# Summing the experts' outputs on TensorE instead of through DRAM

### Which function is being tuned?

```python
e_idx   # the best 2 experts of the best group, per token
gates   # their weights, per token
h = silu(x @ w_gate[e]) * (x @ w_up[e])      # w_gate, w_up: (1024, 512) per expert and layer, f32
y[token] += gate * (h @ w_down[e])           # w_down: (512, 1024)
x = layer_norm(alpha * x + y, g, b)          # then the next layer
```

### What does the change do?

Each pair's outputs stay in SBUF. For each pair VectorE builds a matrix from slots to tokens whose entries are the gates, and TensorE multiplies it with the pair's outputs; the sums of all pairs accumulate in five PSUM banks over the whole stage. The scatter, the loads of `y_rows` and the weighting on VectorE go (the branch for over 64 rows keeps them). To free the banks, gate/up, the transposes and the down product have one bank each where they had two, and the gathered rows are turned in two halves. The down product of expert 0 now comes after gate and up of expert 1. The loads of gate and up of experts 3 and 4 are cut into quarters, each released when the same quarter of expert 0's or 1's product is done. The gather's row numbers are computed first, other row values after. The layer norm's row sum comes out of the additions of the sums to x, and its weights are spread over the partitions during experts 20 to 23.

```diff
         def load_gate_up(layer, e):
             i, u = e // 6, e % 6
             k = slot_of(layer, u)
+            if e in IN_PARTS:
+                for part in range(PARTS):
+                    if part < PARTS - 1:
+                        sp.wait_ge(gu_part, (PARTS - 1) * (len(IN_PARTS) * layer + e - 3) + part + 1)
+                    else:
+                        sp.wait_ge(gu_psum, NE * layer + e - 2)
+                    cs = slice(PC * part, PC * (part + 1))
+                    sp.dma_start(WG[k][:, cs, :], t["w_exp_gate"][layer, e].rearrange("(p c) f -> p c f", c=DC)[:, cs, :]).then_inc(ld_wg[k], 16)
+                    sp.dma_start(WU[k][:, cs, :], t["w_exp_up"][layer, e].rearrange("(p c) f -> p c f", c=DC)[:, cs, :]).then_inc(ld_wu[k], 16)
+                return
...
-            def scatter(q):
-                pool.wait_ge(y_evac, base + 2 * q + 2)
-                pool.indirect_dma_start(
-                    out=yrows_d[layer], out_offset=bass.IndirectOffsetOnAxis(ap=IDXY[:, q:q + 1].bitcast(I32), axis=0),
-                    in_=YP[:, q % NYP, :], in_offset=None,
-                    bounds_check=NROWS - 1, oob_is_err=False).then_inc(st_y[q % NYP], 16)
...
+        def token_sums(layer, q):
+
+            Q = NPAIR * layer + q
+            dve.wait_ge(ix_used, Q + 1)
+            wait(dve, cmb_psum, sums(layer, q - 2, 2))
+            for i, (lo, n) in enumerate(TILES):
+                last = V_.tensor_scalar(OHT[q % 2][:, lo:lo + n], IOTA_PAIR[:, 0:n], TOKS[:, q, i:i + 1], SLOTG[:, q:q + 1],
+                                        ALU.is_equal, ALU.mult)
+            last.then_inc(oht_ready, 1)
...
-                for k in range(2):
-                    dve.wait_ge(ld_y[2 * j + k], 16 * (layer + 1))
-                    V_.scalar_tensor_tensor(x, YG[0:n, 2 * j + k, :], GATE[0:n, 2 * i + k:2 * i + k + 1], x,
-                                            ALU.mult, ALU.add).then_inc(y_used, 1)
-                    dve.wait_ge(y_used, 6 * layer + 2 * j + k + 1)
+                dve.wait_ge(cmb_psum, sums(layer, NPAIR - 1, j))
+                parts = ([bank[b][:, :] for b in SUM_BANKS[i]] if n == 128
+                         else [SMALL_SUM[NS * r:NS * r + NS, :] for r in range(4)])
+                for r, y in enumerate(parts):
+                    w = D // len(parts)
+                    x = X[0:n, i, w * r:w * r + w]
+                    last = V_.tensor_tensor_reduce(x, x, y, 1.0, 0.0, ALU.add, ALU.add, PSUMS[0:n, r:r + 1])
+                link(last)
+                V_.tensor_reduce(LSUM[0:n, i:i + 1], PSUMS[0:n, 0:len(parts)], AX.X, ALU.add).then_inc(y_used, 1)
...
-                nc.scalar.activation(junk, x, ACT.Identity, accum_out=LSUM[0:n, col]).then_inc(ln_part, 1)
...
+            def add_tile(q, i):
+                y, (lo, n) = YP[:, q % NYP, :], TILES[i]
+                first, final = q == 0, q == NPAIR - 1
+                if n == 128:
+                    for half, b in enumerate(SUM_BANKS[i]):
+                        last = mm(bank[b][:, :], OHT[q % 2][:, lo:lo + n], y[:, 512 * half:512 * half + 512], start=first, stop=final)
+                else:
+                    for r in range(4):
+                        last = mm(SMALL_SUM[NS * r:NS * r + NS, :], OHT[q % 2][:, lo:lo + n], y[:, D // 4 * r:D // 4 * (r + 1)],
+                                  start=first, stop=final)
+                last.then_inc(cmb_psum, 1)
...
+            def step(e):
+                E, k, s, v = base + e, e % 2, slot_of(layer, e), e // 2 % 2
+                pe.wait_ge(xg_evac, 2 * (base // 2 + e // 2 + 1))
+                wait(pe, ht_evac, E if e > 1 else base)
+                pe.wait_ge(ld_wg[s], gate_up_loads(layer, e // 6, e % 6))
+                gate_up(XGT[v][:, :, CAP * k:CAP * k + CAP], WG[s], WU[s], gate_up_bank(e),
+                        (ld_wu[s], gate_up_loads(layer, e // 6, e % 6)), gu_part if e + 3 in IN_PARTS else None).then_inc(gu_psum, 1)
+                if e == 0:
+                    find_rows(2)
+                if e == 1:
+                    hidden_turned(0)
+                if e % 2 == 1 and e // 2 + 1 < NPAIR:
+                    gathered(e // 2 + 1, 0)
+                if e > 0:
+                    output(e - 1)
+                if e % 2 == 1 and e // 2 + 1 < NPAIR:
+                    gathered(e // 2 + 1, 1)
+                if e > 0 and e % 2 == 0 and e // 2 + 2 < NPAIR:
                     find_rows(e // 2 + 2)
-                if e % 2 == 1 and e // 2 + 1 < NPAIR:
-                    gathered(e // 2 + 1)
-                if before is not None:
-                    output(*before)
-                pe.wait_ge(h_done, E + 1)
-                wait(pe, ht_evac, E - 1)
-                pe.sem_inc(pe_passed, 1)
-                transpose_h(HID[CAP:2 * CAP, k, :], bank[4 + k]).then_inc(ht_T, 1)
+                if e > 0:
+                    hidden_turned(e)
+                if e >= 2 and e % 2 == 0:
+                    add_pair(e // 2 - 1, STEPS[0:2])
+                if e >= 3 and e % 2 == 1:
+                    add_pair(e // 2 - 1, STEPS[2:3])
+                if e in LN_STEPS:
+                    norm_row(LN_STEPS.index(e))
...
+            for e in range(NE):
+                step(e)
+            output(NE - 1)
+            add_pair(NPAIR - 1, STEPS)
```

More of the change, by code:

```diff
@@ L204, in build_in @@
     XROW = moe(2, D)
+    OHT = [moe(NTOK), HOTS]
+    JUNK = HID.rearrange("p k f -> p (k f)")
     XG = XROW[:, 0, :]
@@ L242, in build_in @@
     dve_own = sem("dve_own")
-    rb_zero, rb_set, tab_psum, tab_sb = (sem(n) for n in ("rb_zero", "rb_set", "tab_psum", "tab_sb"))
+    rb_set, tab_psum, tab_sb = (sem(n) for n in ("rb_set", "tab_psum", "tab_sb"))
     xT_psum, xT_evac, proj_psum, proj_evac = (sem(n) for n in ("xT_psum", "xT_evac", "proj_psum", "proj_evac"))
@@ L265, in build_in @@
     xr_ld = [sem(f"xr_ld{k}") for k in range(2)]
-    st_y = [sem(f"st_y{k}") for k in range(NYP)]
-    ld_y = [sem(f"ld_y{j}") for j in range(6)]
+    ix_used, oht_ready, cmb_psum = sem("ix_used"), sem("oht_ready"), sem("cmb_psum")
     x_alpha, y_used, pe_passed, pool_passed = sem("x_alpha"), sem("y_used"), sem("pe_passed"), sem("pool_passed")
@@ L271, in build_in @@
         sem("cv_" + n) for n in ("in_T", "in", "psum", "h", "u", "z", "lT", "lsb"))
-    more = [{n: sem(f"more{i}_{n}") for n in ("scat", "w", "tok", "gath", "T", "Tevac", "gu", "silu", "h", "hT", "hTe", "dn", "y", "st")} for i in range(DEPTH)]
+    more = [{n: sem(f"more{i}_{n}") for n in ("scat", "w", "tok", "gath", "T", "Tevac", "gu", "silu", "h", "hT", "hTe", "dn", "y", "st", "zero", "yl")} for i in range(DEPTH)]
     def linker(eng, own):
@@ L305, in slot_loads, with gate_up_loads, gate_up_bank, sums @@
         return 16 * (before + 2 * i + u // 3 + 1)
-    def store_count(layer, q):
-        return 16 * (layer * (NPAIR // NYP) + q // NYP + 1)
+    def gate_up_loads(layer, i, u):
+        loads = [(l, e) for l in range(layer + 1) for e in range(NE if l < layer else 6 * i + u + 1)
+                 if slot_of(l, e) == slot_of(layer, u)]
+        return 16 * sum(PARTS if e in IN_PARTS else 1 for l, e in loads)
+    SUM_BANKS = {0: (3, 5), 1: (7, 1)}
+    SMALL_SUM = bank[4][:, 0:D // 4]
+    def gate_up_bank(e):
+        return bank[3 if e == 1 else 2]
+    def sums(layer, pair, j):
+        return 3 * (NPAIR * layer + pair) + j + 1
+    LN_STEPS = (20, 21, 22, 23)
     NPAIR = NE // 2
+    PARTS, IN_PARTS = 4, (3, 4)
+    PC = DC // PARTS
     def row_loads(layer, q):
@@ L429, in experts @@
             load_ln_rows(2 * layer + 1)
+            if layer == 0:
+                sp.dma_start(SCW[0:16, :], t["state_conv"].rearrange("l b w d -> (l b w) d")).then_inc(ld_state, 16)
+                sp.dma_start(SCW[16:19, :], t["conv_w"][0]).then_inc(ld_state, 16)
             load_gate_up(layer, 3)
@@ L447, in experts @@
                 sp.wait_ge(s["st"], 16 * n_more)
+                for j in range(6):
+                    i = STEPS[j // 2]
+                    lo, n = TILES[i]
+                    sp.dma_start(YG[0:n, j, :], token_rows(yrows_d[layer], j % 2, lo, n)).then_inc(s["yl"], 16)
+                sp.wait_ge(s["yl"], 96)
             with sp.Else():
                 sp.nop()
[L451 to L457, removed]
         sp.wait_ge(smp_S, 2)
@@ L617, in experts @@
             with pool.If(full > 0):
+                pool.wait_ge(xg_T, 2 * NPAIR * (layer + 1))
+                nc.gpsimd.memset(XROW[:, 1, :], 0.0).then_inc(s["zero"], 1)
+                pool.wait_ge(s["zero"], 1)
+                for k in range(2):
+                    for lo, n in TILES:
+                        pool.dma_start(token_rows(yrows_d[layer], k, lo, n), XROW[0:n, 1, :]).then_inc(s["scat"], 16)
+                pool.wait_ge(s["scat"], 96)
                 for i, (_, n) in enumerate(TILES):
@@ L804, in experts, with gathered @@
             base = NE * layer
[L805 to L808, removed]
+            def gathered(q, half):
```

(169 more changed lines are left out.)

70 lines of the change are left out of this document (39 added, 31 removed).

### What does the profiler show before the change?

How to read it: one execution, slowest core, us unless ns; L and a number is a source line. 1 busy time by engine, 2 the same in 40 slices (tenths; PEclk the granted TensorE clock), 3 DMA queues, 4 the chain that set the end, 5 groups by cost and what they waited for, 6 DMA issues and landing times.

```text
span 1456.7 us, 14981 instructions
## 1 busy us (share of the span) xinstructions
PE 1287.9 (88%) x5832; PEld 581.2 (40%) x5832; DVE 327.6 (22%) x1087; ACT 258.3 (18%) x569; POOL 120.7 (8%) x168
## 2 busy tenths in 40 slices
PE   8999989899888898988967998989988899899882
PEld 5756545433333333333325774433333333233220
DVE  0052545412111111111004224421111111111004
ACT  1123521211111111111113001021211111111113
POOL 2201210100000001000000000001000100000001
PEclk9999999899999999999988998999999999999996
DMA  7951548599999999999979224549999999999982
GB/s 209 233 190 32 156 145 341 232 394 418 421 420 420 421 420 419 421 420 420 418 269 387 88 101 190 192 186 421 418 423 420 420 422 419 421 420 421 419 336 101
DMA packets 94941, 474.30 MB, mean 326 GB/s; under 512 B 16147, under 2 KB 21827, under 8 KB 78484
## 3 DMA queue, kind: packets, MB, share of 16 engines
q1 hardware_dynamic: 82700, 456.65, 77.9%
q0 software_dynamic: 11104, 13.80, 3.7%
q10 hardware_dynamic: 1064, 2.86, 0.7%
HBM read 474.85 MB, written 22.52 MB: 341 GB/s over the span
## 4 chain that ended last, share of the span: by engine, by line
PE 45%; DMA 38%; SPq 8%; DVE 5%; ACT 1%; issue 1%; POOL 0%; POOLq 0%; ACTq 0%; DVEq 0%
DMA mem<-w_exp_up 35%; PE bank L1615 9%; PE bank L1612 7%; SPq L411 7%; PE bank L1737 7%; PE bank L1331 5%; PE bank L1627 4%; PE bank L1493 4%; PE bank L1278 3%; ACT mem L656 1%; PE bank L1306 1%; DVE mem L1228 1%; PE bank L1563 1%; DMA mem<-w_attn_in 1%; PE bank L1362 1%
## 5 line engine op out<-in xcount | busy, mean ns | idle before, releaser
L1615 PE MATMUL bank<-mem 128*64 128x512 f32 x1024 | 494.4, 639 | 87.6 <-DMA mem<-w_exp_up 87.6
L1612 PE MATMUL bank<-mem 128*64 128x512 f32 x1024 | 504.2, 642 | 3.0 <-ACT mem L656 3.0
L1615 PEld LDWEIGHTS bank<-mem 128*64 128x64 f32 x1024 | 144.9, 147 | 348.6 <-issue 219.0
L656 ACT COPY mem<-bank 64x512 f32<-64x512 f32 (+7 forms) x351 | 168.9, 503 | 543.8 <-PE bank L1627 194.5
L1627 PE MATMUL bank<-mem 128*64 128x512 f32 x1024 | 240.3, 601 | 2.1 <-DVE mem L1200 2.1
L1195 DVE TENSOR_TENSOR mem<-mem,bank 64x512 f32<-64x512 f32 x64 | 44.2, 691 | 608.4 <-ACT mem L659 608.4
L1612 PEld LDWEIGHTS bank<-mem 128*64 128x64 f32 x1024 | 141.1, 147 | 74.0 <-issue 65.1
L659 ACT ACTIVATE mem<-bank 64x512 f32<-64x512 f32 x64 | 37.7, 589 | 585.0 <-PE bank L1615 585.0
L1278 PE MATMUL bank<-mem 128*128 128x128 f32 (+4 forms) x790 | 108.4, 268 | 20.6 <-ACT mem L656 4.7
L1278 PEld LDWEIGHTS bank<-mem 128*128 128x128 f32 (+4 forms) x790 | 80.3, 156 | 114.7 <-issue 97.9
L1627 PEld LDWEIGHTS bank<-mem 128*64 128x64 f32 x1024 | 70.3, 137 | 120.9 <-issue 114.5
(11 more groups left out here) (190 smaller groups left out, 637.5 us busy)
## 6 DMA issues: line engine op xcount, KB each, us to landing
mem<-w_exp_gate SPq DMA_DIRECT2D x64, 2048.0 KB, 32.4
mem<-w_exp_up SPq DMA_DIRECT2D x64, 2048.0 KB, 31.4
mem<-w_exp_down SPq DMA_DIRECT2D x64, 2048.0 KB, 35.3
mem<-w_conv_in SPq DMA_DIRECT2D x6, 2048.0 KB, 19.1
mem<-w_attn_in SPq DMA_DIRECT2D x5, 2048.0 KB, 17.1
mem<-w_attn_out SPq DMA_DIRECT2D x1, 4096.0 KB, 16.4
mem<-cache_k_a SPq DMA_DIRECT2D x16, 256.0 KB, 2.6
mem<-y_rows SPq DMA_DIRECT2D x8, 512.0 KB, 5.9
```

The lines of the kernel that those rows point to most:

```text
L656: return nc.scalar.copy(out, in_)
L1612: mm(out[0:CAP, :], x[:, c, :], wg[:, c, :], start=c == 0, stop=c == DC - 1)
L1615: last = mm(out[CAP:2 * CAP, :], x[:, c, :], wu[:, c, :], start=c == 0, stop=c == DC - 1)
```

### What were the times without the change?

| | |
|---|---|
| median of 3 runs | 1452.91 us (1450.96 to 1454.89) |
| the profiled execution | 1458.39 us, span 1456.7 us |
| busy share of the span | PE 88%, DVE 22%, ACT 18%, POOL 8% |
| moved by DMA | 474.3 MB, mean 326 GB/s |
| chain that ended last | PE 45%, DMA 38% (loads of w_exp_up 35%), DMA queue 8%, DVE 5% |
| TensorE idle before w_exp_up products | 87.6 us |

### What happened to the run time?

New time over old: 0.9665, so faster.

| | before | after |
|---|---|---|
| median | 1451.93 us (4 runs, 1450.03 to 1454.89) | 1403.73 us (4 runs, 1402.48 to 1410.27) |
| ratio | | 0.9665, 95% interval 0.9636 to 0.9693 |
| profiled execution, span | 1456.7 us | 1400.7 us |
| moved by DMA | 474.3 MB | 464.9 MB |

A forecast was written before the change was run, and what follows sets the result against it. It took the weights' DMA, 15.3 us an expert, to set the pace from expert 5 to stage end. Gains of 12 + 8 + 13 = 33 us, plus a few for conv weights, gave 1417 us, range 1402 to 1433.

The forecast's parts named there:

- the start of the stream of weights: Start of each expert stage: refills in quarters some 5 us sooner, expert 1 moved ahead, less a new gap; 6 us per layer.
- the scatters: Expert stages: the scatters' 2.36 MB per layer leave a full DMA, worth up to 5.6 us, 4 taken.
- the tails: After the last down product: scatter, loading of y_rows and one row-sum pass go; 8 and 7 us gained in layers 0, 1.
- The new products on TensorE are hidden: Expert 5 to stage end: added products cost 2.1 us per expert, making TensorE 14.5, under the weights' 15.3.
- the slow starts would go with the waits: Long stretch of the expert stage: TensorE's granted clock of 0.95 shows slow starts after waits, which vanish as the waits go.
- TensorE at half clock sets the pace: Expert stages: added products at half clock, 16.6 us an expert, 73 us lost against 33 gained, 1493 us; slower 0.05.
- Less 1 us a layer for products put before the last down product: End of each expert stage: products put before the last down product take 1 us each off the tails' gain.
- A few us where the conv weights arrive sooner: Where the conv weights arrive: sooner arrival adds a few us to the summed gain of 33.

### Why was the prediction right, and which terms were mis-sized?

The forecast was 1417 us with a range of 1402 to 1433; 1403.73 was measured, 1.7 us inside the range's lower end. The mechanism was right, and the gain of 48.2 us was a third larger than the 36 forecast: the start of the stream of weights, the scatters and the tails all gave more than their terms in the sum, the scatters most of all.

The main cause is in two halves. The round trip through DRAM ended each tail (the time from an expert stage's last down product to the convolution or to the end): with the sums out of PSUM the tails took 17.9 and 19.0 us where they took 28.1 and 28.0, together 19.2 us. This half is read from the two traces; no run puts the round trip back at the end of a stage. And the expert stages, which follow the stream of weights at 420 GB/s, lost 13.5 and 16.0 us, because the stream starts sooner, has no gap and carries no scattered rows: the last weights land 13.2 and 15.6 us sooner, and a stage ends 16.4 us after that landing where it ended 16.8 us after it. With the scatter put back alone the two stages were 16.9 us longer and the kernel took 1419.86 us; with the down product of expert 0 back in front of expert 1, 8.0 us longer and 1409.07 us; with the refills whole again, 6.2 us longer and 1411.07 us. That sums to 31.1, against 29.5 measured; the sum lacks the scatters of two pairs in 16 and the 3.2 us that the new products cost.

Point by point:

- *The new products on TensorE are hidden.* Right. With all but the last pair's left out the kernel took 1403.03 us, and the stages were 1.9 and 1.3 us shorter. The argument that the slow starts would go with the waits held as well: in the stretch from 330 to 690 us the granted clock is 1.00, with TensorE busy for 357.55 of 360 us.
- *TensorE at half clock sets the pace, 1493 us*, the way to a slower kernel. It did not come: a full product of the sum took 0.49 us an instruction (1.97 us for four), and a pair of experts 28.5 us in the kernel after, or 14.3 us an expert, where 14.5 had been reckoned. It was near all the same: TensorE alone would need about 455.8 us a stage (an estimate, the stages less its waits for w_exp_up), 2.4 and 1.5 us less than the stages took.
- *Quarters and the order of expert 0 give 6 us a layer, with a new gap of 1 to 2 us.* The sum was nearly right, its parts were not. The last weights of expert 5 land 6.2 and 7.7 us sooner after the stage's first gate product than before (43.2 and 43.9 us against 49.4 and 51.6). The refills start 5.15 us sooner, but undone one at a time the two cost 2.8 and 3.4 us (quarters) and 4.5 and 3.5 us (order). The order's price is not the gap's alone: with it undone TensorE itself reaches expert 2 4.0 us later. No new gap is seen; DMA's share is 1.03 from 300 to 305 us.
- *The scatters' 2.36 MB are worth up to 5.6 us a layer, 4 taken.* This is the term that was mis-sized most. With the scatters of 14 of the 16 pairs put back the stages were 7.6 and 9.3 us longer, where their 2.2 MB a layer are 5.1 us at 420 GB/s. From before to after, too, the lead of the weights grew by 7.0 and 7.9 us between expert 5 and expert 31. With the same 28 scatters and no row written 0.3 and 0.8 us were left. The share of the queue that carries gathers and scatters, 3.7% of 1418.8 us with rows against 3.0% of 1405.6 us without, is some 10 us for both layers, 5 a layer; the other 2 to 4 us a layer are not in any queue's share, and where they go stays open.
- *The tails give 8 and 7 us.* They gave 10.2 and 9.0. In layer 0 the way from the last down product to the first addition shrank from 12.0 to 3.3 us, and the additions from 6.6 to 5.0 us; too much had been set aside for the evacuation and the last products, which are those 3.3 us.
- *Less 1 us a layer for products put before the last down product.* The cost is there, but something else outweighed it. From the landing of the last w_exp_up to the end of the last down product layer 0 took 16.8 us before (736.55 to 753.39), 16.4 us after (718.4 to 734.9), and 15.5 us with the sums of all pairs but the last left out: the added products took 0.9 us. Two rows of TensorE's timeline before show what came back, those of the first up products of expert 31 (start us, length us, engine, line, operation, and in brackets the idle time and what ended it):

```profile
736.59 1.11 PE L1615 MATMUL bank<-mem 128*64 128x512 f32 x1 [3.00 <-DMA mem<-w_exp_up]
...
737.50 1.06 PE L1615 MATMUL bank<-mem 128*64 128x512 f32 x1
```

and the same after, with the gate products ahead of them:

```profile
717.86 1.07 PE L1659 MATMUL bank<-mem 128*64 128x512 f32 x2
718.48 0.64 PE L1662 MATMUL bank<-mem 128*64 128x512 f32 x1
...
718.96 0.59 PE L1662 MATMUL bank<-mem 128*64 128x512 f32 x1
```

Before, idle time of 3.00 us precedes them and they take 1.11 and 1.06 us; after, TensorE is at work until the weights land, and they take 0.64 and 0.59. What the added products cost came back by the clock. (The Trainium skill, "TensorE: Matmul & The Clock Gate", Part 1, has two clocks, 1.2 and 2.4 GHz, and lets the slower one follow idle time. The trace agrees: 0.50 from 738 to 740 us before, behind the 3.00 us of idle time, and 1.00 from 718 to 735 us after.)
- *A few us where the conv weights arrive sooner.* The convolution waits for ScalarE's copy in both kernels, not for weights. What came instead is 2.4 us in the convolution and routing, 1.4 of it in the products of the convolution (94.83 to 93.40 us).

### What carries over to other kernels?

Where a stream of weights at full rate sets the time, ask of each engine's work whether it begins the stream later, breaks it or shares its transfers: work on TensorE that fills its waits was nearly free here, while 4.3 MB of scattered rows cost 17 us. A round trip through DRAM costs most at the end of a stage, where nothing hides it; sums that stay in PSUM took 9 to 10 us out of each tail. And a chain that lies on one engine for 82% does not say that this engine sets the time: leave its work out, and look at what the first product of the last expert waited for. Nor is such work free without end: TensorE alone would now need about 455.8 us of a stage of 457 to 458, so by that estimate a shorter stream by itself could gain no more than 1.5 to 2.4 us a stage.

### What did the runs show that was not expected?

Rows of 4 KB scattered to DRAM cost about 1.6 times their bytes at the stream's rate (16.9 us against 10.3 us for the 4.32 MB of 28 scatters), while the same scatters with all rows out of bounds cost 1.1 us. The page's "HBM written" does not tell the two apart: 20.43 MB in both kernels and 5.75 MB after, a difference of 28 issues of 128 full rows, written or not; the queue's own bytes do.

The stream's 420 GB/s were the same in the kernel before, after, and with 31 us less of TensorE's work in the stretch. (The Trainium skill, "DMA: Bandwidth & Descriptors", Bandwidth, has 425 GB/s for a transfer of 16 MB; the trace, a stream of loads of 2 MB, comes within about 1% of it at 420.)

The front of the program, up to the first expert, took 275.0 to 283.6 us in the profiles of seven kernels in which the change leaves it nearly as it was. A difference of a few microseconds between two spans was read here from stages, not from spans: the tails of the six experiments agree within 0.1 us.
